# A hybrid block kernel: the attention step's values product placed directly behind its scores product

### Which function is being tuned?

```python
h = rms_norm(x, norm_mix_w)
z = h @ w_in + b_in                       # attention q, k, v and the mLSTM's inputs
aq, ak = apply_partial_rope(...)          # 8 heads of 64
ya = dilated_mixture_attention(aq, ak, av)    # softmax(q k^T + mask) v, causal
qk = silu(causal_short_conv(z[mLSTM q and k], conv_w, conv_b))    # 4 taps
hm = mlstm_chunkwise(mq, mk, mv, mi, mf)
...
mixed = ga * (ya @ w_proj_att) + gb * (yb @ w_proj_mlstm)
x = x + mixed @ w_out
x = x + square(relu(rms_norm(x, norm_mlp_w) @ w_ff1)) @ w_ff2
```

### What does the change do?

In a step s the attention generators of TensorE, VectorE and ScalarE issue the scores of pair s, the values of pair s-2 and the turning of pair s-1. Before, one filler step stood between scores and values, one between values and turning, and none between the turning and the next scores. Now the values follow the scores with nothing between; then come one filler step, the turning, and one filler step. On VectorE the reciprocal of pair s stays behind the first filler step and the copy of the turning now follows it directly. The places at which the gate chain is hooked into the filler move by one: on TensorE from 2, 6, 10 to 3, 7, 11, on VectorE from 0, 3, 7, 11 to 0, 4, 8, 12, on ScalarE from 0, 12 to 0, 13. GpSimd's program and the arithmetic stay as they were.

```diff
--- before.py
+++ after.py
@@ -1141,12 +1141,12 @@
         for s in range(n + 2):
             if s < n:
                 self.pe_att_scores(q, l, s)
-            yield
             if s >= 2:
                 self.pe_att_values(q, l, s - 2)
             yield
             if 1 <= s <= n:
                 self.pe_att_turn(q, l, s - 1)
+            yield
 
     def pe_att_scores(self, q, l, u):
         S, (i, g) = self.S, self.PAIRS[u]
@@ -1187,14 +1187,14 @@
         for s in range(n + 2):
             if s < n:
                 self.dve_att_scores(q, l, s)
+            if s >= 2:
+                self.dve_att_values(q, l, s - 2)
             yield
             if s < n:
                 self.dve_att_inv(q, l, s)
-            if s >= 2:
-                self.dve_att_values(q, l, s - 2)
-            yield
             if 1 <= s <= n:
                 self.dve_att_turn(q, l, s - 1)
+            yield
 
     def dve_att_scores(self, q, l, u):
         S, (i, g) = self.S, self.PAIRS[u]
@@ -1468,15 +1468,15 @@
 
     def pe_filler(self, q, l):
         yield from self.pe_mlstm_gate_inputs(q, l)
-        yield from self.beside(self.pe_mlstm_inputs(q, l), self.pe_mlstm_gates(q, l), (2, 6, 10))
+        yield from self.beside(self.pe_mlstm_inputs(q, l), self.pe_mlstm_gates(q, l), (3, 7, 11))
 
     def act_filler(self, q, l):
         yield from self.act_mlstm_gate_inputs(q, l)
-        yield from self.beside(self.act_mlstm_inputs(q, l), self.act_mlstm_gates(q, l), (0, 12))
+        yield from self.beside(self.act_mlstm_inputs(q, l), self.act_mlstm_gates(q, l), (0, 13))
 
     def dve_filler(self, q, l):
         yield from self.dve_mlstm_gate_inputs(q, l)
-        yield from self.beside(self.dve_mlstm_inputs(q, l), self.dve_mlstm_gates(q, l), (0, 3, 7, 11))
+        yield from self.beside(self.dve_mlstm_inputs(q, l), self.dve_mlstm_gates(q, l), (0, 4, 8, 12))
 
     def pool_filler(self, q, l):
```

### What does the profiler show before the change?

The page is one execution under the profiler, slowest core; times in us unless marked ns, Lnnn a source line. Parts: engine busy times, 40 slices in busy tenths (PEclk is TensorE's granted clock), DMA queues, the critical chain, the costliest instruction groups (busy, mean ns, idle before and its releaser), DMA issues.

```text
span 2604.1 us, 31320 instructions
## 1 busy us (share of the span) xinstructions
PE 2432.1 (93%) x12663; PEld 1944.1 (75%) x12663; DVE 1248.5 (48%) x2540; ACT 1019.2 (39%) x1812; POOL 269.7 (10%) x353
## 2 busy tenths in 40 slices
PE   7998999999999999999999999799999989899777
PEld 6766778778777866778787887688777777688546
DVE  4464565443333445466443333423666663542585
ACT  3344233433232345323342332433555551542662
POOL 1012000000000011100000000000423240000230
PEclk9999999999999999999999999899999999899898
DMA  4212122234433222122333343121000101121001
GB/s 156 80 59 74 65 81 97 85 116 139 146 129 102 74 86 69 53 81 81 117 101 131 128 143 133 38 70 35 10 18 25 33 17 35 58 81 65 33 9 49
DMA packets 99376, 202.12 MB, mean 78 GB/s; under 512 B 7514, under 2 KB 14441, under 8 KB 99105
## 3 DMA queue, kind: packets, MB, share of 16 engines
q1 hardware_dynamic: 89568, 167.92, 19.4%
q0 software_dynamic: 9664, 32.21, 3.8%
HBM read 198.00 MB, written 2.11 MB: 77 GB/s over the span
## 4 chain that ended last, share of the span: by engine, by line
PE 81%; DVE 9%; ACT 7%; issue 2%; DMA 1%; POOL 0%; SPq 0%; DVEq 0%; ACTq 0%
PE ps L716 23%; PE ps L718 22%; PE ps L717 22%; PE ps L811 3%; DVE w_lo L689 2%; PE ps L2257 2%; PE ps L2240 2%; PE ps L1837 1%; PE ps L1158 1%; ACT w_hi L678 1%; ACT gla_Qt L2775 1%; PE ps L1180 1%; PE ps L2124 1%; PE ps L1526 1%; PE ps L2417 1%
## 5 line engine op out<-in xcount | busy, mean ns | idle before, releaser
L689 DVE TENSOR_TENSOR w_lo<-w_stage,w_hi 128x1024 fp32r<-128x1024 f32 (+5 forms) x328 | 371.0, 1172 | 497.5 <-ACT w_hi L678 495.3
L678 ACT ACTIVATE w_hi<-w_stage 128x1024 fp32r<-128x1024 f32 (+5 forms) x328 | 312.6, 1002 | 512.3 <-PE ps L718 512.3
L716 PE MATMUL ps<-hx_hi,w_hi 128*128 128x512 f32 (+1 forms) x1048 | 423.5, 404 | 3.3 <-DVE w_lo L689 3.3
L718 PE MATMUL ps<-hx_hi,w_lo 128*128 128x512 f32 (+1 forms) x1048 | 411.4, 393 | 0.0
L717 PE MATMUL ps<-hx_lo,w_hi 128*128 128x512 f32 (+1 forms) x1048 | 410.9, 392 | 0.0
L716 PEld LDWEIGHTS ps<-hx_hi,w_hi 128*128 128x128 f32 (+1 forms) x1048 | 195.9, 187 | 62.9 <-issue 16.7
L718 PEld LDWEIGHTS ps<-hx_hi,w_lo 128*128 128x128 f32 (+1 forms) x1048 | 195.5, 187 | 45.0 <-issue 0.8
L717 PEld LDWEIGHTS ps<-hx_lo,w_hi 128*128 128x128 f32 (+1 forms) x1048 | 196.1, 187 | 43.3 <-issue 2.2
L716 PE MATMUL ps<-w_hi,hx_hi 128*128 128x512 f32 (+1 forms) x512 | 206.2, 403 | 0.0
L716 PE MATMUL ps<-w_hi,hidden_hi 128*128 128x512 f32 x512 | 201.8, 394 | 0.0
L718 PE MATMUL ps<-w_hi,hidden_lo 128*128 128x512 f32 x512 | 199.4, 389 | 0.0
(11 more groups left out here) (446 smaller groups left out, 4148.3 us busy)
## 6 DMA issues: line engine op xcount, KB each, us to landing
w_stage<-in_w_ff SPq DMA_DIRECT2D x64, 1024.0 KB, 5.3
w_stage<-in_w_in SPq DMA_DIRECT2D x44, 1024.0 KB, 5.1
ada_stage<-in_ada_w POOLq DMA_DIRECT2D x24, 1024.0 KB, 5.6
w_stage<-in_gla_w_in SPq DMA_DIRECT2D x12, 1024.0 KB, 5.1
w_stage<-in_w_out SPq DMA_DIRECT2D x8, 1024.0 KB, 5.1
w_stage<-in_mla_w_in SPq DMA_DIRECT2D x6, 1024.0 KB, 5.2
w_stage<-in_w_proj_att SPq DMA_DIRECT2D x4, 1024.0 KB, 5.1
w_stage<-in_w_proj_mlstm SPq DMA_DIRECT2D x4, 1024.0 KB, 5.0
```

Source lines behind the costliest of these rows:

```text
L678: q.e.activation(hi[:, k, :], self.staged(i)[:, k, :], ACT.Copy).then_inc(*S.w_hi.of(part))
L689: q.e.tensor_tensor(lo[:, k, :], self.staged(i)[:, k, :], hi[:, k, :].bitcast(F32), ALU.subtract).then_inc(*S.w_lo.of(part))
L716: e.matmul(out, a[0], b[0], start=start, stop=False)
L718: return e.matmul(out, a[1], b[0], start=False, stop=stop)
```

### How long did it take before?

| what | value |
|---|---|
| median of 3 runs | 2611.15 us (2609.2 to 2613.86) |
| profiled execution | 2605.9 us, span 2604.1 us |
| TensorE busy | 2432.1 us (93%) |
| VectorE, ScalarE, GpSimd busy | 1248.5 (48%), 1019.2 (39%), 269.7 us (10%) |
| mean granted TensorE clock | 0.974 of full speed |
| TensorE busy, 101 to 360 us (layer 0: attention, then mLSTM) | 243.92 of 259 us |
| TensorE busy, 840 to 1070 us (layer 1: norm, attention) | 218.94 of 230 us |

### What was predicted before the run?

TensorE was taken to bound the kernel where the change acts, losing short waits before the turnings. 19 - 3.8 - 11.1 + 7 - 1.5 gave about 9.5 us slower, taken as 8: 2619 us, range 2603 to 2630.

### What happened to the run time?

The edit hardly moved the run time (+0.23%).

The changed kernel takes 2617.17 us in the median (9 runs, 2613.12 to 2621.97) against 2611.15 us before: a ratio of 1.0023, 95% interval 1.0012 to 1.0033, some 6 us slower (3 to 9 by the interval). TensorE has the same instructions and 2433.2 us of busy time in the profiled execution, so the difference is in waits, in the clock and in how the products follow each other.

What follows compares the result with a forecast made beforehand.

Steps and rivals of the forecast that it cites:

- Slower, about 8 us, to 2619 us: Whole kernel: the likeliest outcome, 8 us slower at 2619 us; slower had a chance of 0.6, within 0.2% 0.2.
- The links behind the split: Gate chain on VectorE's steps 4, 8, 12: turnings wait for bank 7, 9.5 us a layer, 19 in place of 3.8.
- The 11.1 us of the turnings' waits for bank 6: TensorE's turnings: values' copies ahead of split and taps free bank 6 early, so 11.1 us of waits go.
- About 7 us of it return: Values on TensorE: they wait for the turning's copy, still behind split and taps; about 7 us come back.
- the last pair's copy, hidden behind a filler step: End of each layer's attention: the last pair's copy hides behind a filler step, saving some 1.5 us over both layers.
- The sum: All terms together: 19 - 3.8 - 11.1 + 7 - 1.5, about 9.5 us slower.
- Waits let the other engines catch up: Whole kernel: a wait lets other engines catch up, so 8 us was taken in place of about 9.5.
- The way to the other side: VectorE reaches the three gate steps early enough to hide them: faster, about 2600 us, chance of faster 0.2.

### Why was the prediction right?

The main cause: the new order of the products gains some 15 us, and the gate chain, which the change had to hook elsewhere, takes some 21 us away. The chain's three links on VectorE are short, 0.2 to 1.2 us each, and each frees PSUM bank 7, into which the next turning of the attention (the transposes of its probabilities) writes. They came to stand behind a weight split, and the turnings waited 18.2 us in both layers for that bank (3.8 before). With the links issued ahead of the split, at the same steps and with nothing else moved, 0.9 us of these waits is left and the kernel takes 2595 us, against 2617 for the changed kernel and 2611 before. With the links issued first in the old order, the kernel takes 2609.6 us against 2609.7 for the kernel before, timed beside it: there the links' place is worth nothing.

- **Slower, about 8 us, to 2619 us.** Measured were 6 us, 2617.17 (3 to 9 us by the interval).
- **The links behind the split make waits of 5.5, 2 and 2 us a layer, 19 us in all.** They were 5.7, 1.7 and 1.8, together 18.2 for both layers. The reckoning behind the longest also held: the scan's end 9.6 us after the scores began (measured 9.55), TensorE there after 4.1 (4.0).
- **The 11.1 us of the turnings' waits for bank 6, held by the low part of the values, go,** since the values' copies now stand ahead of the split. They did, to the last one.
- **About 7 us of it return as waits of the values for the copy of the turning, and the last pair's copy, hidden behind a filler step, gives 1.5.** Measured 8.6 and 1.4. The longest of these waits, 3.2 us a layer, stands behind ScalarE's activation of the mLSTM's q and k, as the chain of the changed kernel shows in layer 0:

```profile
214.23 3.72 ACT mlstm_qk L1394 x2
217.94 0.95 ACT w_hi L678
...
220.06 1.22 DVE w_lo L689
...
221.35 0.60 DVE probT L1235
...
222.09 1.94 PE ps L1180 x15
```

  In the kernel before, the same split behind the same activation held the turning, through bank 6, for 3.9 us:

```profile
217.40 1.09 PE L1168 MATMUL ps<-constant_columns,prob 128*128 128x128 f32 x4 [3.91 <-DVE y_att_lo L1226]
```

- **The sum.** The forecast added the new waits and took off the old ones, 9.5 us in all. The measured waits give 10.5, and TensorE's idle time in the two attention stretches (each from a layer's first scores to its last values) rose by 10.6. Two terms were missing from the sum. The order saves TensorE about 0.2 us a step, mostly because scores no longer follow a turning directly, by an estimate from one step some 6 us for both layers. Against it the clock: its mean over the stretches, taken to one more digit from the traces' clock records, fell from 0.977 to 0.966, some 3 us of full speed. 10.5 - 6 + 3 is 7.5, and the stretches grew by 7.4 us; TensorE's busy time in them fell by 3.1, as the two terms together ask. So the waits were forecast rightly, but that 8 came so near to the 6 measured is in part luck: a guess of 1.5 us stood where a net gain of 3 was missing.
- **Waits let the other engines catch up,** the reason for taking 8 from 9.5, was a guess. The 8.6 us of waits for copies grew to 11.6 when the waits for bank 7 were taken away, so longer waits do absorb others, by 3 us here. But the time came out below the sum of the waits for another reason, the products' order, to which the prediction gave no price.
- **The way to the other side,** VectorE early enough to hide the three links for about 2600 us, did not come about in this kernel. It is what the kernel with the links first shows: there the same order took 2595 us.

The clock is what makes a wait cost more than its length. The kernel with the links first has the same products in the same order as the changed kernel: in the two stretches TensorE's idle time is 14.4 us less and its busy time 6.0 us less, at a mean granted clock of 0.99 in place of 0.97. In the changed kernel, from the end of the scan's wait, and below from the end of the 3.2 us wait for the copy (us of stretch; busy time of TensorE, weight loads, VectorE, ScalarE, GpSimd; granted clock, DMA share, GB/s):

```profile
146.80:151.50 4.70, 4.66 (x18) 3.72 (x18) 0.51 (x2) 0.38 (x1) 1.18 (x2) 0.69 0.17 65
151.50:155.60 4.10, 4.10 (x26) 3.03 (x26) 1.14 (x6) 1.25 (x5) 1.18 (x2) 1.00 0.00 0
...
221.40:228.20 6.80, 6.11 (x26) 4.95 (x27) 2.12 (x7) 2.01 (x6) 4.07 (x4) 0.50 0.49 157
```

Behind 5.67 us of idling the first matmuls of 512 columns stand 0.43 us apart and later ones 0.23: the lower of the clock's two levels, 1.2 GHz, then 2.4. The Trainium skill, "TensorE: Matmul & The Clock Gate", section "HAM oscillation — how this bites in real kernels", says that matmuls behind a long enough idle gap of TensorE start at the lower clock; the trace agrees in this place. The price does not go by the length of one wait: the shorter one, of 3.2 us, was followed by the longer time at the lower level in layer 0 (in layer 1 it was the other way round), and with the links moved to later steps the waits were shorter in sum (17.4 us against 26.8), but the clock was lower, 0.95 and 0.96.

### What carries over to other kernels?

When steps of two interleaved streams are moved against each other, look at what the moved instruction comes to stand behind on every in-order engine, and not only at its distance in steps: here a link of 0.2 to 1.2 us that came to stand behind a weight split, and once behind the convolution's taps too, cost 1.7 to 5.7 us of TensorE's time. If a short instruction frees a buffer that the critical engine needs soon, issue it ahead of the long work of its step; that alone turned a loss of 6 us into a gain of 16. And when two changes come in one, time them apart: the sum hid both.

### What was not expected of the hardware?

The attention's scores, products of 64 rows, began 0.74 us after the first of six transposes directly ahead of them; the filler's products, of 128 rows and 512 columns, began 0.57 us after the same. The same two steps have more of the kind: the filler's matmuls follow each other at 0.23 us, but the scores, and the values too, which write 64 partitions, began 0.32 us after the start of the last of them. By the estimate above, which instruction follows which on TensorE moved about 6 us in this kernel, with no wait recorded in between. The products differ in rows, columns and written partitions at once, and which of these makes the difference was not tried.
